# Splitting merge, output projection and expert scores of a decoder layer by token group, and moving the first row sums

## Chip, cores and metric

One core of a Trainium2 chip runs the whole kernel as one program. The metric is the device time of one execution in microseconds (us), the median of several runs. Five engines work side by side, each through its own list of instructions in order: PE (TensorE, matmuls), DVE (VectorE), ACT (ScalarE), POOL (GpSimd) and SP (SyncE, which here only issues transfers). An engine waits for another through semaphores. PEld is the loading of weights into TensorE, which runs beside the matmuls. Data lies in the device memory, in an on-chip memory of 128 partitions, or in PSUM, where matmuls write.

## The reference, cut to what matters

The layer has 1056 tokens (1024 prompt, 32 sample) of width 1024. The stages that the change touches are these:

```
merged = ga * (oa @ w_br_a) + gb * (ob @ w_br_b) + gc * (oc @ w_br_c)   # g = sigmoid(xn @ w_in_gates + b)
h = x + merged @ w_out
xn2 = rmsnorm(h)
# PEER: 16384 single-neuron experts, 8 heads, 16 experts per head and token
s1, s2 = (xn2 @ wq).split @ k1.T, ... @ k2.T          # 128 scores each, per head
v1, i1 = top_k(s1, 16); v2, i2 = top_k(s2, 16)
sc, sel = top_k(v1[:, None] + v2[None, :], 16)         # 16 of the 256 pairs
gate = softmax(sc)                                     # per head
y = h + sum_experts gate * gelu(u[e] . xn2) * v[e]     # 128 experts per token
```

Every product is exact in fp32: both operands are split into a rounded high part and the rest (low), and three matmuls high*high, low*high, high*low are summed.

## The kernel before

The experts of a token are found in one of two ways. For the first 384 tokens (three tiles of 128, "gathered") the rows of `u` and `v` that a token chose are fetched by index: `gather_rows` on POOL issues one gather of 128 rows of 4 KB (512 KB) into a ring of six buffers (`ROWS`), and `row_job` on DVE takes one gather and either forms 128 dot products (a u job, L2031) or adds 128 scaled rows (a v job, L2033). There are 3 x 128 u jobs and as many v jobs, 768 in all, in the order of `row_jobs`. For the other 672 tokens ("dense", two halves of 336 columns) all 16384 experts are computed: 128 tiles of 128 rows of `u` (called u tiles below: 48 matmuls of 336 columns each and a gelu on ACT), then a matrix of gates, then 128 tiles of `v`.

The stages from merge on, each a block that all engines enter and leave together:

- `merge` (L1309): 24 steps (8 output tiles x 3 branches), each step three units, one per chunk of 352 tokens. A unit is 24 matmuls of the exact product for the gate and 4 plain fp32 matmuls; ACT takes the sigmoid (L1380), DVE multiplies and adds (L1402, L1405). The weights of a step are loaded into one buffer, rounded by ACT, split by DVE (L1388).
- `project_out` (L1409): 8 steps of 72 matmuls of 352 columns, weights loaded into one buffer whose next load waits for DVE's split of the last; ACT rounds them (L1451); DVE adds to `x` (L1480).
- `clear_semaphores`, then `norm_and_split` (L201): second RMSNorm of all tokens, high and low parts for the gathered (`hs`) and the dense tokens (`hd`), and the gathered tokens turned into rows.
- `choose_experts` for the gathered tokens (tag `rowc`): 16 query products with 384 columns and their scores (one after the other, `q` copied by ACT at L1661); DVE picks the experts of a head while PE goes on; `US` = 13 u tiles lie between the products to keep PE busy. POOL splits the weights (L1606).
- `choose_experts` for the dense tokens (tag `densec`): 16 turns, each a query product, its scores (copied by ACT at L1649) and 6 or 7 u tiles, `UD` = 94 u tiles in all. DVE does the choice of the 672 tokens and, between its steps, row jobs: 21 ahead of the first choice, then 26 in an even and 16 in an odd slot (`ROWS_TURN`), 357 in all. POOL issues the gathers and splits the weights, in a fixed order. The last turn has no u tile behind its scores.
- `build_gate_matrix` (L1784): 84 groups of 8 tokens, with 21 u tiles beside (`BESIDE`) and 63 row jobs (`ROWS_GATE`).
- `add_outputs` (L2038): 32 groups of four v tiles, with the 348 row jobs that are left; then `store_output`.

How many row jobs stand in which stage is fixed by these constants when the program is written; every engine's order is fixed.

Of the kernel before, what the change touches and what calls it, by code (L numbers as in the profile page):

```python
# [40 lines left out]
US = 13  # L41
UD = 94
# [3 lines left out]
ROWS_TURN = (21, 26, 16)  # L46
LEAD = 40
ROWS_GATE = 63
# [152 lines left out]
def norm_and_split(nc, m, sem):  # L201

    spans = [(a, min(a + CH, T)) for a in range(0, T, CH)]
    ident = m.const[:, C_ID:C_ID + P]
    with ExitStack() as ctx:
        sq = ctx.enter_context(nc.sbuf_tensor("n2_sq", [P, 2, T], F32))
        full = ctx.enter_context(nc.sbuf_tensor("n2_full", [P, KT, T], F32))
        root = ctx.enter_context(nc.sbuf_tensor("n2_root", [P, T], F32))
        squared, summed, rooted, inv, scaled, high, x_turned, n_turned, rows_kept = (
            sem(f"n2_{x}") for x in  # L210
            ("squared", "summed", "rooted", "inverted", "scaled", "high", "x_turned", "n_turned", "rows_kept"))

        def split_tile(eng, k):

            eng.wait_ge(high, k + 1)
            eng.tensor_tensor(m.hs[1][:, k, :], full[:, k, 0:TG], m.hs[0][:, k, :].bitcast(F32), ALU.subtract)  # L216
            eng.tensor_tensor(m.hd[1][:, k, :], full[:, k, TG:T], m.hd[0][:, k, :].bitcast(F32), ALU.subtract)

        with nc.Block() as block:

            @block.scalar
            def _(act):
                for k in range(KT):
                    if k >= 2:
                        act.wait_ge(summed, k - 1)
                    act.activation(sq[:, k % 2, :], m.x2[:, k, :], ACT.Square).then_inc(squared, 1)
# [4 lines left out]
                for k in range(KT):  # L231
                    act.wait_ge(scaled, k + 1)
                    act.copy(m.hs[0][:, k, :], full[:, k, 0:TG])
                    act.copy(m.hd[0][:, k, :], full[:, k, TG:T]).then_inc(high, 1)  # L234

                def keep_rows(dst, bank):
                    c = dst.shape[-1]
                    act.copy(dst, m.ps[:, bank:bank + 2, :].rearrange("p b (h c) -> p (b h) c", c=c)).then_inc(rows_kept, 1)

                act.wait_ge(x_turned, 2)  # L240
                for i in range(2):
                    keep_rows(m.y_rows[i], 4 + 2 * i)
                act.wait_ge(n_turned, 1)
                for i in range(2):
                    keep_rows(m.n_rows[i], 2 * i)
                act.wait_ge(x_turned, 3)
                keep_rows(m.y_rows[2], 4)
                act.wait_ge(n_turned, 2)
                keep_rows(m.n_rows[2], 6)

            @block.tensor
            def _(pe):
                def turn(src, i, bank, k):
                    return pe.transpose(m.ps[:, bank + k // 4, k % 4 * P:k % 4 * P + P], src[:, k, i * P:i * P + P], ident)

                for i in range(2):
                    for k in range(KT):
                        mm = turn(m.x2, i, 4 + 2 * i, k)
                    mm.then_inc(x_turned, 1)
# [6 lines left out]
                pe.wait_ge(rooted, len(spans))  # L266
                for k in range(KT):
                    pe.wait_ge(scaled, k + 1)
                    for i in range(2):
                        mm = turn(full, i, 2 * i, k)  # L270
                mm.then_inc(n_turned, 1)
                pe.wait_ge(rows_kept, 2)
                for k in range(KT):
                    mm = turn(m.x2, 2, 4, k)
                mm.then_inc(x_turned, 1)
                for k in range(KT):
                    mm = turn(full, 2, 6, k)
                mm.then_inc(n_turned, 1)
# [13 lines left out]
            @block.gpsimd  # L292
            def _(pool):
                for k in range(1, KT, 2):
                    split_tile(pool, k)

# [35 lines left out]
def project(nc, m, d, sem):  # L332
# [10 lines left out]
    with ExitStack() as ctx:  # L343
# [4 lines left out]
        cleared, picked, ready, skewed, spread = (sem(f"bias_{x}") for x in ("cleared", "picked", "ready", "skewed", "spread"))  # L348
# [960 lines left out]
def merge(nc, m, d, sem):  # L1309
# [3 lines left out]
    w_high, w_low = m.w_spare  # L1313
    with ExitStack() as ctx:
        raw = ctx.enter_context(nc.sbuf_tensor("wg_raw", [P, KT, P], F32))
        wb = ctx.enter_context(nc.sbuf_tensor("wb_ring", [P, 2, 4, P], F32))
        sg = ctx.enter_context(nc.sbuf_tensor("merge_sg", [P, 4, CH], F32))
        b_loaded = [sem("wb_loaded0"), sem("wb_loaded1")]
        loaded, high, low, x_rounded, x_split, done, gated, added, multiplied = (
# [866 lines left out]
def build(nc, d, until=99):  # L2186

    with ExitStack() as ctx:
# [92 lines left out]
        if until == 7:  # L2281
            return m
# [171 lines left out]
```

## Time and profile before

| | us |
|---|---|
| runs (3), lowest / median / highest | 4146.23 / 4149.15 / 4150.95 |
| span of the profiled execution | 4143.8 |
| merge | 915.4 to 1379.4 |
| output projection | 1379.4 to 1482.7 |
| clearing of semaphores | 1482.7 to 1491.2 |
| norm and split | 1491.2 to 1543.5 |
| choice of the gathered tokens (rowc) | 1543.5 to 1751.0 |
| choice of the dense tokens (densec) | 1751.0 to 2737.5 |
| gate matrix | 2737.5 to 3119.7 |
| outputs and store | 3119.7 to 4143.8 |

The span runs from the first to the last instruction of one profiled execution; the runs are timed around it. The stage table was read from where the lines of a stage begin and end on all engines. A windows view gives, for each stretch of time, the busy time of each engine and the number of its instructions; a timeline gives single instructions, with the idle time of their engine ahead of them and what ended it.

### The profile page before, as it was taken

The numbers are of one execution on the slowest core, as the hardware profiler recorded it, in microseconds if no ns is written. First come the engines' busy times: TensorE is split into PE (matmuls) and PEld (weight loads), VectorE is DVE, ScalarE is ACT, GpSimd is POOL, SyncE is SP. The second block draws the span as 40 slices with busy tenths as digits, with TensorE's granted clock in tenths as the row PEclk, the third lists the DMA queues.
The fourth block names the chain that finished last, engine by engine and source line by source line (L and its number), as shares of the span: only waits on it lengthen the run. The fifth ranks groups of instructions, "written<-read, shape, count | busy, mean of one in ns | idle before, by whom it ended". The sixth has DMA issues, their size and how long they took to land. (4 is left out here: it accounts for less than half of the span.)

```text
span 4143.8 us, 54554 instructions
## 1 busy us (share of the span) xinstructions
PE 3577.1 (86%) x21732; PEld 3333.6 (80%) x21732; DVE 2805.2 (68%) x5019; ACT 1096.7 (26%) x1704; POOL 1603.9 (39%) x952
## 2 busy tenths in 40 slices
PE   4899876549999959789999999848886999999998
PEld 3799555428888859789999999848886999999998
DVE  3100425451222338878888998899996999999997
ACT  2111424321111124322222222235552221212211
POOL 0000100000000024288787888723873445545453
PEclk8999868559999979899999999979998999999999
DMA  2121020011111203298788888857768999999997
GB/s 96 56 58 41 9 82 16 7 36 44 42 43 41 78 22 115 78 332 306 266 283 280 289 287 289 289 187 260 258 244 303 353 351 340 355 335 350 342 337 262
DMA packets 311780, 804.09 MB, mean 194 GB/s; under 512 B 26545, under 2 KB 123617, under 8 KB 308107
## 3 DMA queue, kind: packets, MB, share of 16 engines
q0 software_dynamic: 111936, 405.47, 28.1%
q1 hardware_dynamic: 180723, 351.20, 24.9%
q10 hardware_dynamic: 18912, 44.65, 2.8%
q8 instruction: 129, 2.11, 0.2%
q14 instruction: 80, 0.66, 0.0%
HBM read 704.34 MB, written 97.39 MB: 193 GB/s over the span
## 5 line engine op out<-in xcount | busy, mean ns | idle before, releaser
L2003 POOL DMA_INDIRECT rows<-in_v,row_of x384 | 590.4, 1537 | 527.9 <-DVE xn L2033 430.6
L79 PE MATMUL ps<-x_act_high,x_v_high 128*128 128x336 f32 x2048 | 649.4, 317 | 58.7 <-DVE x_v_low L2157 58.7
L2003 POOL DMA_INDIRECT rows<-in_u_rows,row_of x384 | 576.1, 1500 | 301.2 <-DVE row_hid L2031 199.3
L81 PE MATMUL ps<-x_act_high,x_v_low 128*128 128x336 f32 x2048 | 650.5, 318 | 0.0
L80 PE MATMUL ps<-x_act_low,x_v_high 128*128 128x336 f32 x2048 | 648.2, 317 | 0.0
L79 PE MATMUL ps<-hd_high,densec_wq_high 128*128 128x336 f32 x1760 | 566.3, 322 | 94.3 <-ACT densec_kept_act L1638 49.3
L81 PE MATMUL ps<-hd_high,densec_wq_low 128*128 128x336 f32 x1760 | 560.2, 318 | 0.0
L80 PE MATMUL ps<-hd_low,densec_wq_high 128*128 128x336 f32 x1760 | 557.2, 317 | 0.0
L2033 DVE SCALAR_TENSOR_TENSOR xn<-rows,row_hid,xn 128x1024 f32<-128x1024 f32 x384 | 520.6, 1356 | 11.4 <-DMA rows<-in_v,row_of 9.7
L2031 DVE CUSTOM_DVE_ANT_1 rows<-rows,xn 128x1024 f32<-128x1024 f32 x256 | 398.7, 1560 | 74.5 <-DMA rows<-in_u_rows,row_of 73.7
L79 PEld LDWEIGHTS ps<-x_act_high,x_v_high 128*128 128x128 f32 x2048 | 387.4, 189 | 67.2 <-issue 67.2
L79 PEld LDWEIGHTS ps<-hd_high,densec_wq_high 128*128 128x128 f32 x1760 | 333.3, 189 | 117.3 <-issue 70.7
L80 PEld LDWEIGHTS ps<-x_act_low,x_v_high 128*128 128x128 f32 x2048 | 385.5, 188 | 0.0
L81 PEld LDWEIGHTS ps<-x_act_high,x_v_low 128*128 128x128 f32 x2048 | 385.0, 188 | 0.0
L1606 POOL TENSOR_TENSOR densec_wq_low<-densec_wq_raw,densec_wq_high 128x1024 fp32r<-128x1024 f32 x110 | 301.0, 2737 | 104.8 <-ACT densec_wq_high L1631 103.4
L80 PEld LDWEIGHTS ps<-hd_low,densec_wq_high 128*128 128x128 f32 x1760 | 333.3, 189 | 0.0
L81 PEld LDWEIGHTS ps<-hd_high,densec_wq_low 128*128 128x128 f32 x1760 | 332.5, 189 | 0.0
L79 PE MATMUL ps<-x_high_again,w_spare 128*128 128x352 f32 x768 | 270.5, 352 | 39.2 <-DVE x_low L1393 30.5
L216 POOL TENSOR_TENSOR hs_low<-n_full,hs_high 128x384 fp32r<-128x384 f32 x4 | 6.9, 1723 | 742.8 <-ACT hd_high L234 742.8
L2116 ACT CAST x_act_high<-x_act_raw 128x672 fp32r<-128x672 f32 x128 | 90.2, 752 | 746.3 <-DVE x_act_raw L2144 746.3
L81 PE MATMUL ps<-x_high_again,w_spare 128*128 128x352 f32 x768 | 250.9, 327 | 0.0
L2167 DVE TENSOR_TENSOR xn<-xn,ps 128x672 f32<-128x672 f32 x256 | 217.5, 850 | 38.8 <-PE ps L81 35.7
(377 smaller groups left out, 7102.9 us busy)
## 6 DMA issues: line engine op xcount, KB each, us to landing
x_v_raw<-in_v SPq DMA_DIRECT2D x128, 512.0 KB, 12.2
densec_wq_raw<-in_u SPq DMA_DIRECT2D x94, 512.0 KB, 4.5
gates<-gm_out SPq DMA_DIRECT2D x21, 2048.0 KB, 9.9
x_g<-gates SPq DMA_DIRECT2D x32, 1344.0 KB, 14.1
x_act_raw<-kept SPq DMA_DIRECT2D x128, 336.0 KB, 5.4
kept<-densec_kept_act ACTq DMA_DIRECT2D x94, 336.0 KB, 5.4
wg_raw<-in_w_m SPq DMA_DIRECT2D x24, 512.0 KB, 3.7
gm_u_raw<-in_u SPq DMA_DIRECT2D x21, 512.0 KB, 5.3
```

The costliest lines, as they stand in the source:

```text
L79: pe.matmul(out, w[0], x[0], start=first, stop=False)
L80: pe.matmul(out, w[0], x[1], start=False, stop=False)
L81: return pe.matmul(out, w[1], x[0], start=False, stop=last)
L216: eng.tensor_tensor(m.hs[1][:, k, :], full[:, k, 0:TG], m.hs[0][:, k, :].bitcast(F32), ALU.subtract)
L1606: pool.tensor_tensor(w[1][:, j % RING], raw[:, j % 2], w[0][:, j % RING].bitcast(F32), ALU.subtract).then_inc(w_low, 1)
L2003: pool.indirect_dma_start(m.rows[:, s % ROWS, :], None, src, bass.IndirectOffsetOnAxis(ap=m.row_of[:, t, k:k + 1], axis=0)).then_inc(r.loa ...
L2031: dve.tensor_tensor_reduce(row, row, sums, 1.0, 0.0, ALU.mult, ALU.add, hid[:, t, k:k + 1]).then_inc(r.used, 1)
L2033: dve.scalar_tensor_tensor(sums, row, hid[:, t, k:k + 1], sums, ALU.mult, ALU.add).then_inc(r.used, 1)
L2116: sc.copy(act_high[:, g % 2, i], act_raw[:, g % 2, i]).then_inc(act_highs, 1)
L2167: dve.tensor_tensor(dst, dst, m.ps[:, bank:bank + 2, 0:DC], ALU.add).then_inc(added, 1)
```

## The change

Merge, output projection and norm are called once for the gathered tokens (part a, 384 columns, one chunk) and once for the dense ones (part b, 672 columns, two chunks of 336). The order of stages becomes: clear, merge a, output a, norm a, `score_experts` (new: all 16 query products and scores of the gathered tokens, with DVE splitting the weights), merge b, output b, clear, norm b, `choose_experts` for the dense tokens, gate matrix, outputs. All 16 score sets stay in memory that merge has freed. The choice of the gathered tokens becomes a list of steps on DVE (`select_experts`), handed out a few microseconds at a time by `Beside.run`: 2.5 in a product of `score_experts`, 4.2 in a unit of merge b, and when the steps are used up, row jobs (counted at 1.3 each). The gates of the gathered tokens are formed once for all heads (`exp_gates`, `share_gates`). 76 row jobs thus stand ahead of the dense choice: 37 in merge b, 32 in output b and 7 in norm b. The dense choice has `UD` = 107 u tiles (the 13 of `rowc` among them), over turns 1 to 16, and 378 row jobs; the gate matrix has 30 and the outputs 284.

```
-US = 13
-UD = 94
+UD = 107
 BESIDE = 21
...
-ROWS_TURN = (21, 26, 16)
+ROWS_TURN = (10, 28, 18)
 LEAD = 40
-ROWS_GATE = 63
+ROW_US = 1.3
+SCORE_BESIDE = 2.5
+MERGE_BESIDE = 4.2
+OUT_BESIDE = 2.6
+ROWS_GATE = 30
...
-def merge(nc, m, d, sem):
+def merge(nc, m, d, sem, p, beside):
...
+                    if beside:
+                        beside.run(dve, MERGE_BESIDE)
+                if beside:
+                    beside.choose(dve)
+
+            @block.gpsimd
+            def _(pool):
+                if beside:
+                    pool.wait_ge(beside.c.chosen, 1)
+                    gather_rows(pool, m, d, beside.r, beside.r.done + ROWS)
...
+class Beside:
...
+    def run(self, dve, us):
+        self.owed += us
+        while self.owed > 0:
+            taken = next(self.steps, None)
+            if taken is None:
+                row_job(dve, self.m, self.r)
+                taken = ROW_US
+            self.owed -= taken
...
+            first.tag, first.a, first.z, first.chunks, first.raws, first.row_tiles = "a", 0, TG, [(0, TG)], 2, GT
+            rest.tag, rest.a, rest.z, rest.chunks, rest.raws, rest.row_tiles = "b", TG, T, HALVES, 1, 0
+            for p, side in ((first, None), (rest, beside)):
...
+                    merge(nc, m, d, sem, p, side)
+                    project_out(nc, m, d, sem, p, side)
+                if p is first:
...
+                        norm_and_split(nc, m, sem, p, *hs, None)
+                        score_experts(nc, m, d, sem, asked, p, *hs, beside)
+        clear_semaphores()
...
+            norm_and_split(nc, m, sem, rest, *m.hd, beside)
```

On DVE, in the middle of merge, before: one split of weights (L1388) and three units' multiplies and adds stand in a row.

```order
403 L1402 TENSOR_TENSOR merge_sg<-merge_sg,ps 128x352
404 L1405 TENSOR_TENSOR merged<-merged,merge_sg 128x352
405 L1402 TENSOR_TENSOR merge_sg<-merge_sg,ps 128x352
406 L1405 TENSOR_TENSOR merged<-merged,merge_sg 128x352
407 L1402 TENSOR_TENSOR merge_sg<-merge_sg,ps 128x352
408 L1405 TENSOR_TENSOR merged<-merged,merge_sg 128x352
409 L1388 TENSOR_TENSOR w_spare_91<-wg_raw,w_spare_90 128x1024
```

On DVE, in the middle of merge b, now (`rowc_` names belong to the choice of the gathered tokens):

```order
509 L1393 TENSOR_TENSOR w_spare_91<-wg_raw_b,w_spare_90 128x1024
510 L1408 TENSOR_TENSOR merge_sg_b<-merge_sg_b,ps 128x336
511 L1413 TENSOR_TENSOR merged_b<-merged_b,merge_sg_b 128x336
512 L1597 MAX row_gate<-rowc_cand 128x8
513 L1601 MAX_INDEX rowc_pos<-row_gate,rowc_cand 128x8 x3
514 L1630 TENSOR_SCALAR rowc_half<-rowc_pos 128x48
515 L1631 TENSOR_SCALAR rowc_half<-rowc_pos 128x48
516 L1634 CAST rowc_halff<-rowc_half 128x96
517 L1638 TENSOR_TENSOR rowc_picked<-rowc_halff,rowc_iota 128x1536
518 L1408 TENSOR_TENSOR merge_sg_b<-merge_sg_b,ps 128x336
519 L1413 TENSOR_TENSOR merged_b<-merged_b,merge_sg_b 128x336
```

Near the end of merge b, when the choice is done, row jobs (two rows each) stand there:

```order
793 L1393 TENSOR_TENSOR w_spare_91<-wg_raw_b,w_spare_90 128x1024
794 L1408 TENSOR_TENSOR merge_sg_b<-merge_sg_b,ps 128x336
795 L1413 TENSOR_TENSOR merged_b<-merged_b,merge_sg_b 128x336
796 L2187 ISA rows,row_hid<-rows,xn 128x1024
797 L2187 ISA row_hid 128x1
798 L2187 ISA rows,row_hid<-rows,xn 128x1024
799 L2187 ISA row_hid 128x1
800 L2187 ISA rows,row_hid<-rows,xn 128x1024
801 L2187 ISA row_hid 128x1
802 L2187 ISA rows,row_hid<-rows,xn 128x1024
```

Between two units' work there is now either part of the choice or three to four row jobs, each of which waits for its gather.

On POOL, from norm into the dense choice, before (`x21` means 21 such instructions in a row):

```order
45 L1606 TENSOR_TENSOR rowc_wq_low<-rowc_wq_raw,rowc_wq_high 128x1024 x29
46 L1539 UNCONDITIONAL_BRANCH
47 L1602 UNCONDITIONAL_BRANCH
48 L1606 TENSOR_TENSOR densec_wq_low<-densec_wq_raw,densec_wq_high 128x1024 x2
49 L2003 DMA rows<-in_u_rows,row_of 128x1024 x21
50 L1606 TENSOR_TENSOR densec_wq_low<-densec_wq_raw,densec_wq_high 128x1024
51 L2003 DMA rows<-in_u_rows,row_of 128x1024 x3
```

On POOL now, from merge b on:

```order
40 L2159 DMA rows<-in_u_rows,row_of 128x1024 x43
41 L1327 UNCONDITIONAL_BRANCH
42 L1505 UNCONDITIONAL_BRANCH
43 L2159 DMA rows<-in_u_rows,row_of 128x1024 x32
44 L1437 UNCONDITIONAL_BRANCH
45 L287 UNCONDITIONAL_BRANCH
46 L2159 DMA rows<-in_u_rows,row_of 128x1024
47 L224 TENSOR_TENSOR hd_low<-n_full_b,hd_high 128x672 x4
48 L2159 DMA rows<-in_u_rows,row_of 128x1024 x6
49 L226 UNCONDITIONAL_BRANCH
50 L1841 UNCONDITIONAL_BRANCH
51 L1845 TENSOR_TENSOR wq_low<-wq_raw,wq_high 128x1024 x2
```

The 29 splits of the first choice are gone, the first gathers stand in merge b, output b and norm b, and four instead of 21 gathers follow the first two splits of the dense choice.

On SP, the end of the dense choice before, and then now: 13 loads of u tiles followed the last query weights, 21 do.

```order
171 L1562 DMA densec_wq_raw<-in_w_q 128x1024
172 L1562 DMA densec_wq_raw<-in_u 128x1024 x6
173 L1562 DMA densec_wq_raw<-in_w_q 128x1024
174 L1562 DMA densec_wq_raw<-in_u 128x1024 x13
175 L1539 UNCONDITIONAL_BRANCH
```

```order
206 L1801 DMA wq_raw<-in_w_q 128x1024
207 L1801 DMA wq_raw<-in_u 128x1024 x6
208 L1801 DMA wq_raw<-in_w_q 128x1024
209 L1801 DMA wq_raw<-in_u 128x1024 x21
210 L1792 UNCONDITIONAL_BRANCH
```

The loads run ahead of the scores by about two turns, so the rows after the last query weights are those of the last turns; the eight more are the tiles that now stand in and behind them.

## Rows read from the trace of the kernel before

**Rows 1.** The page: span, and busy time of each engine.
```profile
span 4143.8 us, 54554 instructions
PE 3577.1 (86%) x21732; PEld 3333.6 (80%) x21732; DVE 2805.2 (68%) x5019; ACT 1096.7 (26%) x1704; POOL 1603.9 (39%) x952
```

**Rows 2.** Windows: stretch, length, busy us (instructions) by engine, clock, DMA share, GB/s.
```profile
700.00:800.00 100.00, 47.69 (x381) 38.95 (x378) 45.05 (x77) 36.41 (x57) 9.55 (x4) 0.57 0.02 8
915.40:1379.40 464.00, 454.44 (x2304) 389.85 (x2304) 101.40 (x152) 71.69 (x105) 0.00 (x0) 0.98 0.15 41
1379.40:1482.70 103.30, 95.81 (x576) 95.52 (x576) 31.09 (x40) 16.28 (x16) 0.00 (x0) 0.95 0.23 83
1482.70:1491.20 8.50, 0.00 (x0) 0.01 (x1) 0.00 (x0) 0.00 (x0) 0.00 (x0) 0.61 0.00 1
1491.20:1543.50 52.30, 27.05 (x96) 18.07 (x96) 29.09 (x19) 26.29 (x34) 16.35 (x8) 0.67 0.00 0
1543.50:1751.00 207.50, 177.32 (x1104) 176.26 (x1104) 177.88 (x710) 74.45 (x109) 70.89 (x29) 0.93 0.29 97
1751.00:2737.50 986.50, 863.70 (x5472) 838.67 (x5472) 863.81 (x1924) 245.41 (x387) 769.89 (x467) 0.96 0.82 282
2737.50:3119.70 382.20, 331.04 (x2370) 310.31 (x2370) 365.48 (x872) 207.73 (x249) 210.56 (x63) 0.97 0.70 250
3119.70:4143.80 1024.10, 955.58 (x6144) 947.08 (x6144) 951.09 (x888) 213.67 (x257) 487.01 (x348) 0.98 0.94 334
```

**Rows 3.** Windows: the end of densec, columns as above.
```profile
2686.00:2737.50 51.50, 1.08 (x9) 0.69 (x7) 49.55 (x141) 4.48 (x9) 10.07 (x11) 0.53 0.46 140
```

**Rows 4.** Timeline, ACT in merge: start, duration, line, operation, [idle before <- releaser].
```profile
936.23 0.56 ACT L1380 ACTIVATE merge_sg<-ps,gates_b 128x352 f32<-128x352 f32 x1 [5.58 <-PE ps L1352]
...
1004.61 0.56 ACT L1380 ACTIVATE merge_sg<-ps,gates_b 128x352 f32<-128x352 f32 x1 [5.65 <-PE ps L1352]
...
1010.83 0.56 ACT L1380 ACTIVATE merge_sg<-ps,gates_b 128x352 f32<-128x352 f32 x1 [4.73 <-PE ps L1352]
```

**Rows 5.** Timeline, ACT (casts) and DVE (adds) in the output projection.
```profile
1396.86 1.05 ACT L1451 CAST w_spare<-wo_raw 128x1024 fp32r<-128x1024 f32 x1 [5.03 <-DMA wo_raw<-in_w_out]
1402.75 1.05 ACT L1451 CAST w_spare<-wo_raw 128x1024 fp32r<-128x1024 f32 x1 [4.84 <-DMA wo_raw<-in_w_out]
...
1400.07 1.42 DVE L1480 TENSOR_TENSOR xn<-xn,ps 128x352 f32<-128x352 f32 x3 [0.90 <-PE ps L81]
...
1411.60 1.49 DVE L1480 TENSOR_TENSOR xn<-xn,ps 128x352 f32<-128x352 f32 x3 [6.54 <-PE ps L81]
```

**Rows 6.** Timeline, ACT at the start of rowc: copies of two query products.
```profile
1557.95 0.48 ACT L1661 COPY rowc_q<-ps 128x384 f32<-128x384 f32 x1 [2.29 <-PE ps L81]
...
1563.04 0.48 ACT L1661 COPY rowc_q<-ps 128x384 f32<-128x384 f32 x1 [3.65 <-PE ps L81]
```

**Rows 7.** Timeline at the start of densec: POOL's first gather and next split, ACT's first scores.
```profile
1760.84 1.05 POOL L2003 DMA_INDIRECT rows<-in_u_rows,row_of  x1
...
1790.21 2.65 POOL L1606 TENSOR_TENSOR densec_wq_low<-densec_wq_raw,densec_wq_high 128x1024 fp32r<-128x1024 f32 x1
...
1798.21 0.89 ACT L1649 COPY densec_sc<-ps 128x512 f32<-128x512 f32 x3
```

**Rows 8.** Timeline, ACT in densec: copies of the scores of successive turns.
```profile
1911.43 0.89 ACT L1649 COPY densec_sc<-ps 128x512 f32<-128x512 f32 x3
...
1969.15 0.89 ACT L1649 COPY densec_sc<-ps 128x512 f32<-128x512 f32 x3
...
2035.14 0.89 ACT L1649 COPY densec_sc<-ps 128x512 f32<-128x512 f32 x3
```

**Rows 9.** Groups by line: a row job in the gate matrix, then in densec.
```profile
L2031 DVE CUSTOM_DVE_ANT_0 rows<-rows,n_rows 128x1024 f32<-128x1024 f32 x32 | 38.6, 1207 | 0.0
...
L2031 DVE CUSTOM_DVE_ANT_1 rows<-rows,xn 128x1024 f32<-128x1024 f32 x234 | 370.1, 1583 | 55.6 <-DMA rows<-in_u_rows,row_of 55.2
```

**Rows 10.** The page: PE's waits in the outputs (busy, mean ns | idle, releaser).
```profile
L79 PE MATMUL ps<-x_act_high,x_v_high 128*128 128x336 f32 x2048 | 649.4, 317 | 58.7 <-DVE x_v_low L2157 58.7
```

More of the change, by code:

```diff
@@ L1 @@
+import math
 from contextlib import ExitStack
@@ L265, in _ @@
                     mm.then_inc(summed, 1)
[L266 to L278, printed above, removed]
+                if tiles:
+                    pe.wait_ge(scaled, KT)
+                for v in range(min(3, tiles), len(turns)):
+                    turn(v)
             @block.vector
             def _(dve):
+                if beside:
+                    beside.run(dve, 9.0)
                 for b, (a, z) in enumerate(spans):
@@ L1704, in _, with next_slot @@
[L1704 to L1708 removed]
+                slot, spent = 0, 0.0
+                whole = (1.66 * nt, 1.66 * nt + 0.41 * nt + 2.26 * nt + 0.5 + 1.56 * nt)
+                def next_slot(n):
+                    nonlocal slot, spent
+                    while r.done < upto(n):
+                        row_job(dve, m, r)
+                    slot, spent = n + 1, 0.0
@@ L1778, in _ @@
-                dve.wait_ge(expd, HEADS)
-                gate_sums(HEADS - 1, dve, step, after)
-                if not c.rows:
-                    dve.scalar_tensor_tensor(m.row_of[:], c.e2, float(NK), c.e1, ALU.mult, ALU.add)
+                for us in select_experts(dve, m, c, next_slot):
+                    spent += us
+                    part = min(1.0, spent / whole[slot % 2])
+                    while r.done < upto(slot - 1) + int((upto(slot) - upto(slot - 1)) * part) and slot < TURNS:
+                        row_job(dve, m, r)
@@ new lines, in build @@
+        clear_semaphores()
+        with ExitStack() as dense:
+            m.hd = (sb(dense, "hd_high", [P, KT, TD], F32R), sb(dense, "hd_low", [P, KT, TD], F32R))
+            norm_and_split(nc, m, sem, rest, *m.hd, beside)
+            m.e1, m.e2, m.gate = (sb(dense, x, [P, NT - GT, P]) for x in ("e1", "e2", "gate"))
+            c = Mem()
+            c.tag, c.nt, c.tiles = "densec", NT - GT, [(t - GT, tile_rows(t)) for t in range(GT, NT)]
+            c.e1, c.e2, c.gate, c.row_of = m.e1[:], m.e2[:], m.gate[:], None
+            choose_experts(nc, m, d, sem, c, r)
+            build_gate_matrix(nc, m, d, sem, r)
```

624 lines of the change are left out of this document (367 added, 257 removed).

## Prediction

> **What bounds the kernel now.** I read the page first, then windows cut at the stage borders, then single instructions inside each stage. PE is busy 86% of the span [rows 1], but that is an average over stages with different limits. The windows [rows 2] show PE filled in merge (454 of 464 us), in the output projection (96 of 103) and in the last stage (956 of 1024). In the gathered tokens' choice (1543.5 to 1751.0) PE works 177 of 207.5 us and DVE 178: PE is fed with u tiles there while DVE chooses. In the gate matrix DVE is the fuller engine, 365 of 382 us against PE's 331. And the dense choice ends with 51.5 us in which PE does 1 us of work and DVE 50 [rows 3]. So the thing to look for is DVE time that stands alone, and the place that the change offers for it: merge, where DVE is busy for 101 of 464 us [rows 2].
>
> The profiled execution has a span of 4143.8 us; the median run is 4149.15, so 5.35 us lie around the span. I sum the change on the span and carry the same difference to the median.
>
> **Merge.** A unit takes 6.22 us (1010.83 - 1004.61, [rows 4]) for 352 columns; PE is gapless, so I scale it by columns: 6.79 for 384, 5.94 for 336. 24 units of part a (163 us) and 48 of part b (285) are the 448 that 72 units took. What is paid again is a start and an end: 464.0 - 448 = 16 us. **+16.**
>
> DVE's new work in merge b must fit beside PE. Per unit it has 5.94 us; its own multiply, add and half a split take some 1.6, the handed-out steps are counted at 4.2 by the code's prices. A row job takes 1.21 alone [rows 9], so 3.2 of them make 3.9, together 5.5 of 5.94. Tight, but PE has four sets of PSUM, so ACT and DVE may be about three units late before PE feels it. The first row jobs wait for the first gather after the choice; with that slack and the ends of the blocks I put **+8** (0 if the slack hides it, 20 if it comes late on every step).
>
> **Output projection.** A step of 72 matmuls takes 11.5 us (1411.60 - 1400.07, [rows 5]), 0.16 us each; the first step took 20.7 (from 1379.4), 9.2 more. Part a has 24 matmuls of 384 columns in a step, 4.2 us, less than its weights need: load, cast and split follow one another in one buffer, 5.9 us, as the first two casts, 5.89 apart, show it where PE wasn't the limit [rows 5]. So a = 7 x 5.9 + 4.2 + 9.2 = 55. Part b has 48 matmuls, 7.4 us; DVE has a split of 1.2, two adds of 0.5 and four row jobs of 1.2 to 1.3, together 7.2. Two engines of the same length don't mesh fully, I take 7.8: 8 x 7.8 + 9.2 + 5 for the gates formed there = 77. **+28** on 103.3 (between +18, if b takes 7.4 and no more, and +48, next part).
>
> **Norm, clears.** 52.3 us for all tokens [rows 2], in which four engines' 99 us lie half behind one another. Two calls cost between 52 (all by tokens) and 105 (all fixed); part a's squares, sums and splits are a third, its turning into rows is as before. I take 32 + 40, the 40 with six gathers at its end. **+20** (0 to +52). Clears: 170 in place of 136 semaphores at 8.5 us [rows 2]: **+2**.
>
> **Scores of the gathered tokens.** Two query products lie 5.09 us apart (1563.04 - 1557.95, [rows 6]), so 16 take 81; with load, cast and split in front and the last scores behind, 93. DVE adds to it a split and 2.5 us of choice in a product, 3.7 of 5.09. The 207.5 us of the old stage go: **-114.** Two thirds of that is work that moved (13 u tiles, below), one third DVE that now runs beside merge b.
>
> Up to the dense choice: 16 + 8 + 28 + 20 + 2 - 114 = **-40**.
>
> **Dense choice.** Turns are 57.7 and 66.0 us long (1969.15 - 1911.43, 2035.14 - 1969.15, [rows 8]), with six and seven u tiles: a u tile costs 8.27, a query product with its scores 8.1. Between first and last scores now stand 100 u tiles and 14 products, 940 us; before it was 1798.2 [rows 7] to 2686 [rows 3], 888: +52. The end was 51.5 us; now seven u tiles (58) stand behind the last scores and run beside DVE's last head, with some 8 for the last gelus and sums: +15. At the start POOL issued 21 gathers ahead of the third split, 1760.84 to 1790.21 [rows 7], 1.40 us each, and the first u tile waited for it; now four stand there, 17 x 1.4 = 24 less, of which I count 18, since the loads then become late: -18. DVE gets 21 more row jobs at 1.58 [rows 9], 864 + 33 = 897 of 1036, so PE stays the limit. **+49** (+35 if the tail shrinks to the u tiles alone and the whole 24 are won, +70 if DVE is late in the 18-job slots by 1.5 us a turn).
>
> **Gate matrix.** 33 row jobs fewer at 1.2 us [rows 9] on the fullest engine: 40; DVE is busy 96% there, I take **-36** (0 if PE's gaps are not DVE's, -40).
>
> **Outputs.** 64 jobs fewer, 77 us of DVE, in a stage where PE waits 58.7 us in all for DVE's split of the values [rows 10]. That is 1.8 us a group of four tiles; two jobs fewer in a group free 2.4, but only those ahead of that split count, one in two or three: 0.8 x 32 = **-25** (0 to -58).
>
> Sum: -40 + 49 - 36 - 25 = **-52**, span 4092, median **4097**.
>
> **Rival 1, slower: row jobs beside merge come at a slow pace.** DVE takes its list in order, so a row job that waits for its gather holds the next unit's multiply, and behind it ACT's sigmoid and PE. 69 jobs stand there. At 1.2 to 1.3 us each they fit; from about 2.05 us each (0.75 x 69 = 52) the gain is eaten, and at 2.2 the kernel takes **4160**. For it: in densec the job's mean is 1.58 and it idled 55.6 us for gathers [rows 9]; and DVE jobs with two inputs run nearly without break beside POOL's issuing. Against it: alone, with DVE in row jobs, a gather took 1.40 us [rows 7], and in merge POOL has no split to do. Chance 0.09.
>
> The Trainium skill has a rule for this, SBUF — State Buffer, section "SBUF: two separate sides": a transfer issued by POOL has its descriptors written by POOL's cores, and DVE operations that hold the port that both share keep them from it, so that the transfer engines stand idle. [...] The pace of 1.40 us in rows 7, with DVE in such jobs, speaks against a stop of that size; no run here shows it for merge.
>
> **Rival 2: PE runs at half clock in output a.** With 4.2 us of matmuls and then a wait in every step of 5.9, PE could be granted 1.2 GHz: a stretch with PE 48% busy from 700 to 800 has 0.57 [rows 2]. Then a step takes 8.4 of PE alone, 8 x 2.5 = +20: **4117**. Against it: 71% busy is nearer to rowc (85%, clock 0.93) than to that. Chance 0.14.
>
> The Trainium skill, TensorE: Matmul & The Clock Gate, section "HAM oscillation — how this bites in real kernels", describes such a loop: short bursts of matmuls with a wait for weights between run cold in every step. [...]
>
> **Rival 3: the moved row jobs don't pay where they leave.** If PE's waits in the gate matrix and in the outputs come from the turn of semaphores and not from DVE's length, the -36 and -25 stay away: -52 + 61 = +9, **4158**; with half of it 4128. Against it: DVE 96% busy in the one, the named releaser in the other [rows 2, 10]. Chance 0.04 for all, 0.06 for half.
>
> **Rival 4, better:** part b of norm and output cost no more than their share and the tail of densec vanishes: -20 more, **4077**. Chance 0.10.
>
> **How the numbers follow.** My forecast 4097, with 4072 to 4122 about it, gets 0.57. Range: down to rival 4 and the lower ends of norm and outputs, 4064; up past rival 2 and half of rival 3, to 4140; left out are rivals 1 and 3 in full. A measurement of this kernel can tell about 0.2%, 8 us, from no change. Slower by more: rivals 1 and 3 in full and a little for what I don't see, 0.10; within 0.2%: 0.06, partial forms of them; faster: 0.84.
>
> **What would show it.** In the changed profile: score stage about 93 us with copies 5.1 apart; merge b's sigmoids 5.9 apart to the end, also where row jobs stand (if 7 or more there, rival 1); output a's casts 5.9 apart at clock 1.0 (8 and 0.5: rival 2); densec some 1036 us with PE busy to its last 10; gate matrix near 346; outputs near 999. Wrong I'd be above all if DVE's idle in merge b names gathers, or if densec's turns grow beyond 66.

## The result, and the profile after

The changed kernel takes 4093.96 us (median of 4 runs, 4089.25 to 4096.05) against 4150.05 for the kernel before, measured beside it: ratio 0.9865, 95% interval 0.9851 to 0.9879. That is 56 us, the profiled span went from 4143.8 to 4091.9, 52 us. The forecast was 4097.

The page of the changed kernel, span and busy time (to be held against [rows 1]):

```profile
span 4091.9 us, 54745 instructions
PE 3569.0 (87%) x21732; PEld 3338.8 (82%) x21732; DVE 2847.2 (70%) x5035; ACT 1100.2 (27%) x1723; POOL 1428.8 (35%) x936
```

PE does the same 21732 matmuls and DVE a little more. POOL issues the same 768 gathers; its 175 us less are shorter issues (1031 us in all for 1167) and 16 splits of weights fewer. The work was laid differently, none of PE's or DVE's was saved. The stages of the changed kernel as windows (stretch, length, busy us of PE, PEld, DVE, ACT and POOL with the number of instructions, clock, DMA share, GB/s), in order: merge a, output a, norm a, scores, merge b, output b, norm b, dense choice, gate matrix, outputs with store. The two clears take 6.9 and 3.3 us between them.

```profile
924.00:1099.00 175.00, 166.05 (x768) 140.30 (x768) 54.01 (x72) 41.12 (x57) 0.00 (x0) 0.96 0.33 109
1099.00:1152.50 53.50, 39.61 (x192) 37.58 (x193) 17.62 (x24) 11.79 (x17) 0.00 (x0) 0.87 0.32 108
1152.50:1180.80 28.30, 13.76 (x64) 9.89 (x64) 11.06 (x13) 15.80 (x24) 4.82 (x4) 0.76 0.00 1
1180.80:1268.80 88.00, 80.58 (x480) 80.30 (x480) 44.16 (x139) 29.37 (x48) 0.00 (x0) 0.94 0.30 98
1268.80:1582.00 313.20, 288.08 (x1536) 251.76 (x1536) 244.70 (x738) 56.99 (x84) 54.82 (x43) 0.96 0.40 133
1582.00:1672.50 90.50, 65.98 (x384) 64.20 (x384) 60.88 (x99) 13.71 (x16) 39.40 (x32) 0.86 0.76 263
1675.80:1721.90 46.10, 11.41 (x32) 6.79 (x32) 26.39 (x28) 14.22 (x19) 15.58 (x11) 0.61 0.24 80
1721.90:2754.80 1032.90, 960.01 (x6096) 931.86 (x6096) 894.16 (x1895) 252.15 (x406) 821.61 (x495) 0.99 0.84 288
2754.80:3099.60 344.80, 320.35 (x2370) 310.19 (x2370) 327.24 (x822) 209.16 (x250) 151.74 (x30) 0.98 0.62 227
3099.60:4091.90 992.30, 948.10 (x6144) 947.46 (x6144) 881.37 (x791) 214.88 (x257) 291.64 (x284) 0.98 0.90 311
```

Beside the stages of before [rows 2], with the forecast of each:

| | before | forecast | after |
|---|---|---|---|
| merge (a + b) | 464.0 | 488 | 175.0 + 313.2 = 488.2 |
| output projection | 103.3 | 55 + 77 | 53.5 + 90.5 = 144.0 |
| norm | 52.3 | 32 + 40 | 28.3 + 46.1 = 74.4 |
| clears | 8.5 | 10.5 | 10.2 |
| rowc, then scores | 207.5 | 93 | 88.0 |
| all up to the dense choice | 835.6 | -40 | -31 |
| dense choice | 986.5 | +49 | 1032.9, +46 |
| gate matrix | 382.2 | -36 | 344.8, -37 |
| outputs and store | 1024.1 | -25 | 992.3, -32 |

The first stages of the program end 1.7 us later, without any change in them.

Three things are seen in the timeline. First, merge b where row jobs stand. ACT's sigmoids (start, duration, line, operation, [idle before <- what ended it]), 5.94 us apart in the choice part, then among the row jobs, then at the end:

```profile
1492.55 0.54 ACT L1383 ACTIVATE merge_sg_b<-ps,gates_b 128x336 f32<-128x336 f32 x1 [5.41 <-PE ps L1355]
...
1498.49 0.54 ACT L1383 ACTIVATE merge_sg_b<-ps,gates_b 128x336 f32<-128x336 f32 x1 [4.46 <-PE ps L1355]
...
1516.31 0.54 ACT L1383 ACTIVATE merge_sg_b<-ps,gates_b 128x336 f32<-128x336 f32 x1 [5.41 <-PE ps L1355]
1524.02 1.05 ACT L1370 CAST w_spare<-wg_raw_b 128x1024 fp32r<-128x1024 f32 x1 [7.17 <-DMA wg_raw_b<-in_w_m]
1524.97 0.53 ACT L1383 ACTIVATE merge_sg_b<-ps,gates_b 128x336 f32<-128x336 f32 x1
1528.90 0.54 ACT L1383 ACTIVATE merge_sg_b<-ps,gates_b 128x336 f32<-128x336 f32 x1 [3.39 <-PE ps L1355]
...
1558.58 0.54 ACT L1383 ACTIVATE merge_sg_b<-ps,gates_b 128x336 f32<-128x336 f32 x1 [5.39 <-PE ps L1355]
1564.53 0.54 ACT L1383 ACTIVATE merge_sg_b<-ps,gates_b 128x336 f32<-128x336 f32 x1 [5.40 <-PE ps L1355]
```

ACT's cast waits for weights that land late beside the gathers, the next sigmoid comes 8.7 us after the one before, and the one after that only 3.9. PE does not feel it:

```profile
1505.00:1565.00 60.00, 59.03 (x317) 50.80 (x315) 51.43 (x88) 9.10 (x14) 44.82 (x35) 1.00 0.94 347
```

That is the stretch of merge b with the row jobs, PE busy 59 of 60 us at a granted clock of 1.00, with 347 GB/s moved. DVE does wait for gathers there (what waited, for what, us in total, times, longest; 1500 to 1582):

```profile
DVE rows L2187 <- DMA rows<-in_u_rows,row_of: 11.9, 9, 4.3
```

PE's only wait for DVE in the 60 us is one of 0.5 us.

Second, the end of a stage with gathers. POOL's last gather, the next stage's first cast, and for comparison the first cast behind merge a, where POOL has nothing to do:

```profile
1573.69 0.94 POOL L2159 DMA_INDIRECT rows<-in_u_rows,row_of  x1 [0.31 <-issue]
```

```profile
1581.99 0.75 ACT L1473 CAST x_high_b<-merged_b 128x672 fp32r<-128x672 f32 x1 [15.09 <-PEq L1327]
```

```profile
1099.07 0.51 ACT L1473 CAST x_high_a<-merged_a 128x384 fp32r<-128x384 f32 x1 [1.47 <-PEq L1327]
```

The same at the ends of merge b, output b and norm b, as windows:

```profile
1565.00:1582.00 17.00, 0.00 (x0) 0.00 (x0) 5.32 (x10) 1.88 (x4) 7.80 (x7) 0.59 0.73 248
...
1664.10:1672.50 8.40, 0.00 (x0) 0.00 (x0) 0.00 (x0) 0.00 (x0) 1.82 (x2) 0.50 0.65 222
1708.60:1721.90 13.30, 0.00 (x0) 0.00 (x0) 0.00 (x0) 0.00 (x0) 5.63 (x6) 0.50 0.71 237
```

In the last two no engine but POOL does anything, and POOL only issues gathers for the next stage; together they are 21.7 us, and merge b's end adds about 10 behind DVE's last row job at 1571.3.

Third, output b's weights (size, median us from issue to landing), and those of output a:

```profile
wo_raw_b<-in_w_out SPq DMA_DIRECT2D x8, 512.0 KB, 6.3
```

```profile
wo_raw_a<-in_w_out SPq DMA_DIRECT2D x8, 512.0 KB, 3.5
```

### The profile page after: what moved, and what is told of

Its sections match the earlier page's. It is cut to its first block and busy times, and to the rows that moved or that the text cites. A ratio compares the mean times of both kernels' runs of the same rounds, so it can differ in the third digit from the quotient of the medians.

```text
span 4091.9 us, 54745 instructions
## 1 busy us (share of the span) xinstructions
PE 3569.0 (87%) x21732; PEld 3338.8 (82%) x21732; DVE 2847.2 (70%) x5035; ACT 1100.2 (27%) x1723; POOL 1428.8 (35%) x936
## 5 line engine op out<-in xcount | busy, mean ns | idle before, releaser
L83 PE MATMUL ps<-hd_high,wq_high 128*128 128x336 f32 x1968 | 632.2, 321 | 100.4 <-ACT kept_act L1877 55.5
L85 PE MATMUL ps<-hd_high,wq_low 128*128 128x336 f32 x1968 | 624.7, 317 | 0.0
L84 PE MATMUL ps<-hd_low,wq_high 128*128 128x336 f32 x1968 | 621.9, 316 | 0.0
L83 PEld LDWEIGHTS ps<-hd_high,wq_high 128*128 128x128 f32 x1968 | 371.4, 189 | 126.9 <-issue 70.2
L84 PEld LDWEIGHTS ps<-hd_low,wq_high 128*128 128x128 f32 x1968 | 371.6, 189 | 0.0
L85 PEld LDWEIGHTS ps<-hd_high,wq_low 128*128 128x128 f32 x1968 | 370.5, 188 | 0.0
L1845 POOL TENSOR_TENSOR wq_low<-wq_raw,wq_high 128x1024 fp32r<-128x1024 f32 x123 | 335.1, 2725 | 68.7 <-ACT wq_high L1870 67.2
L1877 ACT ACTIVATE kept_act<-ps 128x336 f32<-128x336 f32 x214 | 96.5, 451 | 616.1 <-PE ps L85 616.1
L83 PE MATMUL ps<-x_high_b,w_spare 128*128 128x336 f32 x512 | 177.2, 346 | 37.0 <-DVE w_spare L1483 28.6
L2063 ACT COPY gm_out<-ps 128x512 f32<-128x512 f32 x168 | 172.4, 1125 | 127.2 <-PE ps L2048 127.2
```

What stands on the lines that cost most here:

```text
L83: pe.matmul(out, w[0], x[0], start=first, stop=False)
L84: pe.matmul(out, w[0], x[1], start=False, stop=False)
L85: return pe.matmul(out, w[1], x[0], start=False, stop=last)
L1845: pool.tensor_tensor(w[1][:, j % RING], raw[:, j % 2], w[0][:, j % RING].bitcast(F32), ALU.subtract).then_inc(w_low, 1)
L1877: act.activation(hid[:, e % 2, a:z], m.ps[:, 3 + i, 0:DC], ACT.Gelu).then_inc(gelu_done, 1)
L2063: act.copy(out[:, blk % 2, :, at:at + 4].rearrange("p n t -> p t n"), m.ps[:, 2 * (g % 2) + b, :].rearrange("p (t n) -> p t n", t=4)).then ...
```

## Experiments

All ratios are to the kernel before, measured beside each run on the same chip, with 95% intervals. Differences of a few us between two runs are also given by the spans of their profiled executions, since the medians of the kernel before lie between 4146.45 and 4150.05.

**The cover for the choice: f_choice_alone.** Theory: the gain is DVE's choice of the gathered tokens, hidden beside merge b. Rival: merge b pays for what stands beside it.

```
-SCORE_BESIDE = 2.5
-MERGE_BESIDE = 4.2
+SCORE_BESIDE = 0.0
+MERGE_BESIDE = 0.0
```

> The changed kernel, but nothing of the gathered tokens' choice stands beside the scores or merge b; all of it follows merge b's last unit, and merge b has no row job (its 37 go to the last stage). Theory: the change gains by hiding this DVE work beside PE: eight heads at about 19.5 us, 155 us, now stand alone, less the 7 us of row jobs at merge b's end, and the outputs, which a_no_ahead, c_out_plain and b_no_rows show to be flat up to about 316 jobs, take 321: 4094 + 155 - 7 + 5 = 4247. Rival: merge b is slowed by the work beside it as much as that work would take elsewhere; then clearly less, 4170 or below.

Measured: 4254.95 us, ratio 1.0259 (1.0241 to 1.0277), 161 above the changed kernel. Windows of this kernel's merge b, up to PE's last matmul, then the choice alone, then the end:

```profile
1267.90:1564.50 296.60, 287.98 (x1536) 252.14 (x1536) 74.49 (x112) 56.08 (x82) 0.00 (x0) 0.98 0.22 64
1564.50:1720.50 156.00, 0.00 (x0) 0.00 (x0) 153.49 (x675) 0.43 (x1) 0.00 (x0) 0.51 0.00 0
1720.50:1734.00 13.50, 0.00 (x0) 0.00 (x0) 0.77 (x2) 0.52 (x1) 5.82 (x6) 0.50 0.66 233
```

PE needs 296.6 us for merge b with nothing beside it and needed 295.7 with everything beside it (1268.8 to 1564.5, the end of its last matmul in the changed kernel). The 156 us of choice cost merge b nothing. The theory holds.

**The cover for the last head: e_no_tail.** The 107 u tiles stand in 15 turns, none behind the last scores.

```
-            while e < UD * n // TURNS:
+            while e < UD * n // (TURNS - 1) and e < UD:
```

> The changed kernel, but the 107 u tiles of the dense choice stand in turns 1 to 15, none in the turn behind the last scores, as before the change. Theory: the seven tiles there are what covers DVE's last head; moved ahead they make the turns 58 us longer and the last head stands alone again for about 50 us: dense choice 1033 to about 1080, total 4140. Rival: DVE's own list sets the end of the stage and PE has slack in the turns: no change, 4094.

Measured: 4142.32 us, ratio 0.999 (0.998 to 0.9999). Two windows of its dense choice, to the end of the turns' u tiles and the stretch behind it:

```profile
2690.00:2750.00 60.00, 55.55 (x353) 53.43 (x351) 44.31 (x82) 12.53 (x21) 49.48 (x33) 1.00 0.89 312
2750.00:2784.00 34.00, 0.00 (x0) 0.00 (x0) 33.51 (x118) 1.71 (x4) 10.64 (x12) 0.54 0.60 184
2784.00:2806.00 22.00, 0.32 (x2) 0.35 (x3) 20.05 (x25) 0.84 (x1) 0.87 (x1) 0.50 0.10 32
```

PE is idle for the 56 us behind 2750, as it was for 51.5 us before the change [rows 3]; the dense choice takes 1082.4 us in this trace in place of 1032.9. The theory holds. Without the seven u tiles behind the last scores the changed kernel loses 48 us, almost as much as the whole change gains. The 13 tiles that left the first choice had to stand somewhere, and the place behind the last scores was free.

**The ends of the stages: a_no_ahead.** No gathers ahead at the ends of merge b, output b and norm b; the dense choice begins with six.

```
-                    gather_rows(pool, m, d, beside.r, beside.r.done + ROWS)
+                    gather_rows(pool, m, d, beside.r, beside.r.done)
...
-                if beside:
-                    gather_rows(pool, m, beside.d, beside.r, beside.r.done + ROWS)
...
+                gather_rows(pool, m, d, r, start + ROWS)
                 split(0)
```

> The changed kernel, but POOL does not issue the six gathers ahead at the end of merge b, output b and norm b; the next stage's POOL list begins with them. Theory: these three ends wait for POOL's last gathers and for what POOL still has to do for them (10.6, 8.4 and 13.3 us from the last work of the other engines to the next stage, against 1.5 us where POOL is idle), so about 28 us go there, some 6 come back where the next stage's first rows are later: 4072. Rival: that time is the fixed price of leaving and entering a stage; the ends stay as they are, 4094.

Measured: 4076.04 us, ratio 0.9829 (0.9813 to 0.9846), 18 under the changed kernel by the medians and 23 by the spans. Merge b, output b and norm b of this kernel:

```profile
1266.70:1570.30 303.60, 288.16 (x1536) 252.07 (x1536) 244.64 (x738) 57.01 (x83) 48.40 (x37) 0.98 0.39 127
1570.30:1654.60 84.30, 64.47 (x384) 62.94 (x384) 60.83 (x99) 13.71 (x16) 40.72 (x32) 0.88 0.79 282
1658.20:1695.60 37.40, 12.35 (x32) 7.38 (x32) 26.83 (x28) 14.22 (x19) 16.99 (x11) 0.64 0.29 98
```

They are 9.6, 6.2 and 8.7 us shorter, 24.5 together; the dense choice became 1.6 longer. In the changed kernel these three stages ended 6.9 to 8.3 us after the start of POOL's last gather; with the gathers moved behind the border, merge b's next stage follows DVE's last job by less than a microsecond. The theory holds in sign, place and, by the spans, in size.

**What a row job costs and gives: b_no_rows, c_out_plain.** On top of a_no_ahead, the first has no row job ahead of the dense choice (76 more in the outputs, 360), the second none in output b (32 more, 316).

```
             if taken is None:
-                row_job(dve, self.m, self.r)
-                taken = ROW_US
+                break
```

> As a_no_ahead, but merge b, output b and norm b have the choice alone and no row job; the 76 jobs go to the last stage (360 in place of 284). Theory: row jobs beside merge cost little there: without them merge b loses 7 us of DVE behind PE's last matmul, output b about 10, norm b up to 8, and the outputs get 76 x 0.5 = 38 us (the price per job that the change itself showed there, 32 us for 64 jobs): 10 to 20 us slower than a_no_ahead. Rival 1 of the prediction: the row jobs hold PE in merge b and output b by more than they save later; then this is faster than a_no_ahead by 10 or more.

```
-OUT_BESIDE = 2.6
+OUT_BESIDE = 0.0
```

> As a_no_ahead, but output b has no row job; its 32 go to the last stage. Theory: output b's step of 8.75 us (7.4 of matmuls) comes from weights that land later beside the gathers (6.3 us in place of 3.5) and from DVE's row jobs in the same list; without both a step takes 7.4, the stage some 12 us less, and the outputs 32 x 0.5 = 16 more: 0 to 6 us slower than a_no_ahead. Rival: the step is long for another reason (PE's clock, the start), the stage keeps its length: 16 slower.

Measured: b_no_rows 4089.48 us, ratio 0.986 (0.9843 to 0.9876), 13 above a_no_ahead, as expected. c_out_plain 4059.44, ratio 0.9789 (0.9773 to 0.9806): 17 *under* a_no_ahead (10 by the spans), where 0 to 6 above was expected. The stage that was thought to pay for it, the last one, is the reason. The last stage of a_no_ahead, c_out_plain and b_no_rows, each from its own trace:

```profile
3075.80:4068.80 993.00, 948.65 (x6144) 948.01 (x6144) 881.52 (x791) 214.97 (x257) 291.65 (x284) 0.98 0.90 311
```

```profile
3063.00:4058.60 995.60, 951.33 (x6144) 947.46 (x6144) 914.84 (x839) 213.26 (x257) 378.48 (x316) 0.98 0.93 327
```

```profile
3049.80:4086.60 1036.80, 957.43 (x6144) 948.92 (x6144) 966.01 (x906) 212.79 (x257) 507.00 (x360) 0.98 0.94 336
```

The last number in brackets before the clock is POOL's gathers, the row jobs of the stage: 284, 316 and 360. From 284 to 316 the stage grows by 2.6 us, from 316 to 360 by 41. Up to some 316 jobs DVE has room beside PE and a job there is nearly free; beyond it a job costs 0.9 us. PE's waits in this stage show the bend too, c_out_plain first, then b_no_rows:

```profile
L83 PE MATMUL ps<-x_act_high,x_v_high 128*128 128x336 f32 x2035 | 644.6, 317 | 33.9 <-DVE x_v_low L2312 33.9
L83 PE MATMUL ps<-x_act_high,x_v_high 128*128 128x336 f32 x2028 | 643.8, 317 | 69.0 <-DVE x_v_low L2311 69.0
```

PE waits 34.0 us for DVE's split of the values with 284 jobs (the changed kernel), 33.9 with 316, 58.7 with 348 (the kernel before, [rows 10]) and 69.0 with 360. Where exactly the bend lies is not known: f_choice_alone with 321 jobs took 1004.1 us in this stage, 8.5 more than with 316, of which 3.8 are that wait.

So the 32 jobs in output b bought 2.6 us and cost 15.4: output b without them takes 68.9 us in place of 84.3.

```profile
1574.50:1643.40 68.90, 62.03 (x384) 61.57 (x384) 25.09 (x35) 13.71 (x16) 0.00 (x0) 0.92 0.29 102
```

The 37 in merge b and 7 in norm b are another matter: without them (b_no_rows against c_out_plain) merge b is 8.0 us shorter (297.4 against 305.4), norm b 3.9 (32.7 against 36.6), and the outputs 41 longer.

**What set the output projection's step: d_wo_two, h_two_plain.** Two buffers for its weights, on top of a_no_ahead; the second is d_wo_two without the row jobs in output b.

```
-        raw = ctx.enter_context(nc.sbuf_tensor(f"wo_raw_{p.tag}", [P, KT, P], F32))
+        raw = ctx.enter_context(nc.sbuf_tensor(f"wo_raw_{p.tag}", [P, 2, KT, P], F32))
...
-                    if n:
-                        sp.wait_ge(low, n)
-                    sp.dma_start(raw[:], d["w_out"][n]).then_inc(loaded, 16)
+                    if n >= 2:
+                        sp.wait_ge(low, n - 1)
+                    sp.dma_start(raw[:, n % 2], d["w_out"][n]).then_inc(loaded[n % 2], 16)
```

> As a_no_ahead, but the output projection's weights are loaded into two buffers, so that a load no longer waits for the split of the last step. Theory: load, cast and split in a row are what sets output a's step of 5.8 us (PE has 4.2) and output b's of 8.75: output a falls from 53 to about 44, output b by 8 to 10, in all 17 us under a_no_ahead. Rival: in output b DVE's own list (7.3 us a step) and the row jobs set the step: only output a gains, 9 us.

> c_out_plain and d_wo_two together: no gathers ahead at the ends, no row job in output b, two buffers for the output projection's weights. Theory: output a takes 44 as in d_wo_two and output b, then with PE alone at 7.4 a step, 65 to 69: 4059 - 9 = 4050. Rival: the two gains are the same time seen twice: 4059.

Measured: d_wo_two 4060.56 us, ratio 0.9792 (0.9776 to 0.9808), 15 under a_no_ahead by the medians and 10 by the spans (4058.7 against 4068.8), where 17 was expected; h_two_plain 4051.22, ratio 0.9768 (0.975 to 0.9785). Output a and output b in d_wo_two:

```profile
1094.90:1138.80 43.90, 36.27 (x192) 35.63 (x192) 17.98 (x24) 11.79 (x16) 0.00 (x0) 0.88 0.39 132
1560.90:1644.20 83.30, 63.89 (x384) 63.33 (x384) 60.84 (x99) 13.72 (x16) 44.07 (x32) 0.87 0.81 286
```

Output a falls from 53.2 to 43.9: one buffer, with load, cast and split in a row, had set its step. Output b falls by 1 (84.3, 83.3) where 8 to 10 was expected, so for the stage as a whole the rival was right, though not for its reason. DVE's adds wait for PE now, from the third step on 7.41 us apart, as long as PE's matmuls take; but the second cast waits for its weights at the start, where the load of `x` and the first gathers run:

```profile
1601.38 0.50 DVE L1500 TENSOR_TENSOR xn<-xn,ps 128x336 f32<-128x336 f32 x1 [0.78 <-PE ps L85]
...
1608.79 0.51 DVE L1500 TENSOR_TENSOR xn<-xn,ps 128x336 f32<-128x336 f32 x1 [0.78 <-PE ps L85]
```

```profile
1581.57 1.04 ACT L1469 CAST w_spare<-wo_raw_b 128x1024 fp32r<-128x1024 f32 x1 [11.50 <-DMA wo_raw_b<-in_w_out]
```

There was little left to win. The first adds of successive steps lie 8.6 us apart on the mean in the changed kernel, from which the expectation was worked out, but 7.9 in a_no_ahead, on which this run stands, and 7.6 here: 2 us in seven steps, of which the start takes 1 back. Without row jobs two buffers change nothing in output b (68.5 in h_two_plain, 68.9 in c_out_plain). So the length of output b in a_no_ahead came from the row jobs: of the 15.4 us that c_out_plain saves, 6.0 lie ahead of the first adds (the second cast comes that much later beside gathers), 4.8 in the seven steps, and 4.6 behind the start of the last adds, where DVE's last row jobs stand.

**The price of a u tile: g_u_banks.** Two pairs of PSUM banks for the u tiles of the dense choice, in the changed kernel.

```
-                    if n and kind == "u":
-                        pe.wait_ge(gelu_done, 2 * n)
-                    bank = 0 if kind == "q" else 3
+                    if n >= 2 and kind == "u":
+                        pe.wait_ge(gelu_done, 2 * (n - 1))
+                    bank = 0 if kind == "q" else 2 + 2 * (n % 2)
```

> The changed kernel, but the u tiles of the dense choice alternate between two pairs of PSUM banks, so that a tile no longer waits for the gelu of the last one. Theory: of the 8.27 us of a u tile (the price of the moved tiles) 0.6 is that wait; 100 pairs of neighbours give up to 55 us (the trace names ACT's gelu for 55.5 us of PE's idle time): 4040. Rival: DVE, POOL's splits or the gathers are hardly faster than PE in these turns and take over: 4075 or above.

Measured: 4071.89 us, ratio 0.982 (0.9803 to 0.9838), 22 less: between theory and rival, and close to the rival. PE's waits in 1760 to 2690 by group of instructions (count | busy, mean ns | idle before, released by), first in the changed kernel, then here:

```profile
L83 PE MATMUL ps<-hd_high,wq_high 128*128 128x336 f32 x1803 | 578.1, 321 | 53.6 <-ACT kept_act L1877 51.7 <-POOL wq_low L1845 1.9
```

```profile
L83 PE MATMUL ps<-hd_high,wq_high 128*128 128x336 f32 x1856 | 594.7, 320 | 32.1 <-POOL wq_low L1845 32.0
```

The wait for the gelu is gone, and 32 us of waiting for POOL's split of the weights stand in its place. As the rival had it, another engine takes over: POOL, which issues the gathers between its splits.

**One part of the change in the kernel before: j_before_gate.** 32 row jobs moved from the gate matrix to the outputs.

```
-ROWS_GATE = 63
+ROWS_GATE = 31
```

> The kernel before, with one part of the change alone: 31 row jobs in the gate matrix in place of 63, the other 32 go to the last stage (380). Theory: a row job is worth 1.14 us in the gate matrix (DVE is the limit there: 36.6 us for 33 in the change), and 0.94 in the outputs beyond some 316 (41 us for 44 between c_out_plain and b_no_rows): 382 to 345, outputs 1010 to 1040, net -6. Rival: the gate matrix was shorter in the change for another reason; then the kernel is 30 slower.

Measured: 4156.31 us, ratio 1.0015 (1.0005 to 1.0024). Its gate matrix and its last stage:

```profile
2739.20:3085.10 345.90, 320.91 (x2370) 310.77 (x2370) 328.34 (x824) 207.92 (x249) 132.44 (x31) 0.97 0.63 228
3085.10:4153.50 1068.40, 969.86 (x6144) 961.36 (x6144) 986.19 (x936) 212.22 (x257) 570.47 (x380) 0.96 0.93 336
```

The kernel became 7 us slower where 6 faster was expected. The gate matrix falls from 382.2 to 345.9, 1.13 us a job, as in the change, so the rival is out. The outputs grow from 1024.1 [rows 2] to 1068.4, 1.38 us a job, more than the 0.94 expected: so late a job costs more than it saves in the gate matrix. 29.6 of the 44.3 us are PE's wait for DVE's split (88.3 for 58.7 [rows 10]); 14.3 are PE's own busy time, at a granted clock of 0.96 for 0.98. That the gate matrix's gain stays whole in the change is because its jobs did not go to the outputs, but to the stages ahead: merge, output projection, norm and dense choice.

**All together: i_all.** h_two_plain with g_u_banks.

> h_two_plain with g_u_banks. Theory: the gains lie in different stages and add up: 4051 - 22 = 4029. Rival: with the dense choice shorter its gathers and splits come closer together, and less than half of the 22 is left: 4041 or above.

Measured: 4032.07 us (4029.03 to 4033.57), ratio 0.9712 (0.9695 to 0.9728), 117 us under the kernel before. These runs were made on another chip than those of h_two_plain, so the ratios are compared: 0.0056 less is 23 us, with some 10 us of uncertainty, where 22 was expected. The dense choice takes 1012.8 us in place of the 1032.9 of the changed kernel. The gains add up.

## Why the prediction was right, and where it was not

**The whole.** 4097 was forecast, 4093.96 came, and of the rows of the table all but two, output projection and outputs, came within 5 us. That the sum is this close is luck: up to the dense choice the stages came 9 us worse than forecast and the first stages end 2 later, the dense choice came 3 better, the gate matrix 1 and the outputs 7. The mechanism was the one named: DVE time that stood alone, beside u tiles or behind the last scores, now lies beside PE work that has to be done anyway. f_choice_alone shows it for the gathered tokens' choice (156 us that cost merge b nothing), e_no_tail for the last head (48 us). These are losses of the changed kernel without one of its parts, not shares of the 56 us: the change also pays 24 us more in merge, 41 in the output projection and 22 in norm.

**Merge.** Scaling a unit by its columns gave 5.94 us, the trace shows 5.94. The second start and end at 16 us and the 8 for the hand-over gave 488, measured 488.2. But the 8 were put on the first gather (DVE waits 4.3 us for it) and on the ends of the blocks together, and PE felt nothing of the first: it was busy 59 of 60 us. What took the time was the end of the stage: DVE's row jobs behind PE's last matmul, to 1571.3, and POOL's gathers behind those, to 1582.0. The size was right, the cause only in part, so the 0.2 us are luck. Two signs that the prediction named came without harm: DVE's idle time in merge b names gathers (11.9 us), and one sigmoid came 8.7 us after the last, because a cast ahead of it waited for weights; PE lost 0.5 us.

**Output projection: the step that failed.** "I take 7.8: 8 x 7.8 + 9.2 + 5 for the gates formed there = 77". It took 90.5. The first and the last step's first add:

```profile
1598.65 0.50 DVE L1501 TENSOR_TENSOR xn<-xn,ps 128x336 f32<-128x336 f32 x1
...
1658.60 0.51 DVE L1501 TENSOR_TENSOR xn<-xn,ps 128x336 f32<-128x336 f32 x1 [3.43 <-PE ps L85]
```

By the terms of the sum: ahead of the first add 22.0 us were put (7.8 + 9.2 + 5) and 16.7 came, for the seven steps between 54.6 and 60.0, and behind 1658.60 nothing was put and 13.9 came. The steps' excess cancels against the start; what failed is the end. There DVE still has row jobs behind PE's last matmul (to 1664.1), and the stage ends 8.4 us after them, because POOL issues gathers ahead; a_no_ahead takes the gathers away, c_out_plain the row jobs. The sum of DVE's list was right (1.24, 2 x 0.50 and 4 x 1.22, 7.1 us of busy time a step); a step took 8.6. Its loads land later beside gathers (6.3 us against 3.5), and six of the seven later casts wait for them; with no row jobs (c_out_plain) a step takes 7.2 on the mean. Output a at 55 was right: 53.5, with its steps set by load, cast and split, until a second buffer made it 43.9. (The two casts from which its 5.9 was read are the second and third of their stage, not the first two; the reading holds.)

**Norm.** 32 and 40 forecast, 28.3 and 46.1 measured. The same omission: six gathers were named at the end of norm b, but not that the stage waits for them for 13.3 us, 7 of issuing and 6 behind it. Without them it takes 37.4 (a_no_ahead).

**Dense choice.** +49 forecast, +46 measured. The terms held: the first scores come 28.4 us after the stage's start in place of 47.2 (-19 for -18), from the first to the last scores it is 941 us (940 were put), and 63 follow (66 were put). No turn is longer than 66.0. e_no_tail has the tail by itself.

**Gate matrix and outputs.** -36 and -37. In the outputs -25 was taken and -32 came. The wait that was named, PE's for DVE's split, did fall by 24.7 (58.7 to 34.0), but the rule behind the size ("only those ahead of that split count, one in two or three") is not what the runs show, so that agreement is luck. There is a bend at some 316 jobs: 64 jobs fewer are 32 that gave 29 us (1024.1 to 995.6, two different kernels) and 32 that gave 3. At the mean price of 0.5 us a job the last 32 look worth moving; moving them into output b cost 15 us.

**Rival 1** (row jobs beside merge come slowly) did not come true in merge b, in spite of 347 GB/s. In output b the row jobs cost 15 us, but not by the rival's mechanism: no row job there waits for its gather; the late weights and the row jobs behind PE's last matmul make the loss. The rule of the Trainium skill that the prediction names, SBUF — State Buffer, section "SBUF: two separate sides", says that POOL is kept from writing descriptors while DVE runs an operation in a 2-port mode. That the row jobs are such operations was not shown, and the prediction took it for granted. The trace shows no such stop: 35 gathers were issued in 60 us of a DVE busy for 51.

**Rival 2** (half clock in output a) did not come true. The clock granted over the stage was 0.87 and most of what is missing belongs to the start:

```profile
1104.00:1124.00 20.00, 15.82 (x73) 15.18 (x73) 8.94 (x14) 5.69 (x10) 0.00 (x0) 0.83 0.37 118
1124.00:1150.00 26.00, 22.18 (x112) 21.10 (x113) 7.25 (x9) 4.19 (x4) 0.00 (x0) 0.93 0.24 81
```

With waits of about 1.3 us in a step of 5.8 the mean clock was 0.93 in the later part, that is, mostly the higher of its two levels, 2.4 GHz. In the loop that the Trainium skill describes (TensorE: Matmul & The Clock Gate, section "HAM oscillation — how this bites in real kernels") the wait is longer than the matmuls of a step; in output a it is shorter, so it is not the same loop, as the prediction had it, and the trace shows none.

**Rivals 3 and 4.** The moved jobs paid in the gate matrix in full (j_before_gate). The gain beyond the forecast that rival 4 spoke of lay there to be had, mostly in the places it named: without row jobs and gathers ahead, output b takes 69.0 us and norm b 32.7 (b_no_rows), where by tokens their shares are 65.7 and 33.3. a_no_ahead, c_out_plain and d_wo_two together (h_two_plain) are worth 43 us.

## What to carry to other kernels

A bound engine's idle neighbour is worth filling, but price a moved piece of work at both ends by the margin and not by the mean: the last 32 row jobs were worth 2.6 us where they left (the outputs) and cost 15 where they went (output b). Where a stage ends for all engines together, look for what the slowest queue still does for the *next* stage; issuing ahead across such a border delays the border itself. And look first for the stretch in which the busiest engine does nothing: seven u tiles laid there were worth 48 us.

## What was not expected of the hardware

From the start of POOL's last gather to the next stage it took 8.3, 7.2 and 6.9 us in the changed kernel, where the next stage follows merge a, which has no gathers, after 1.5 us of ACT's idle time. It is about as long as a gather takes to land in this kernel (median 5.9 us in output b). What POOL does in that time the trace does not show, and whether the border waits for the landing stays open; that moving the gathers shortens the three stages by 24.5 us is shown by a_no_ahead. Merge b ends 7.3 us after its last gather's start there too (1563.0 to 1570.3), but DVE's last job ends only 0.5 us before that border, so it can't be told there which of the two sets it.
